# The end of a layer norm: the bias stored early, the scaled rows added to it by accumulating transfers

**Trace summary.** How to read it: one execution, slowest core, us unless ns; L and a number is a source line. 1 busy time by engine, 2 the same in 40 slices (tenths; PEclk the granted TensorE clock), 3 DMA queues, 4 the chain that set the end, 5 groups by cost and what they waited for, 6 DMA issues and landing times.

```text
span 274.0 us, 4349 instructions; the slowest of 8 cores (271.6 to 274.0 us)
## 1 busy us (share of the span) xinstructions
PE 263.2 (96%) x1728; PEld 239.9 (88%) x1728; DVE 170.2 (62%) x254; ACT 134.5 (49%) x252; POOL 28.5 (10%) x38
## 2 busy tenths in 40 slices
PE   8979999999999999999999999999999999999990
PEld 8658899999888999988889999988889998899870
DVE  0337760797999924452996915452987819478636
ACT  2455830858667404442855325433756338363520
POOL 0430000000320500002002200002004000000300
PEclk9999999999999999999999999999999999999996
DMA  5989955130774203000370204000394104002002
GB/s 97 273 296 233 355 123 208 50 108 0 138 263 138 79 0 123 32 0 2 116 243 25 79 0 150 7 2 0 111 331 193 56 2 154 0 2 77 2 0 77
DMA packets 8947, 28.39 MB, mean 104 GB/s; under 512 B 992, under 2 KB 1888, under 8 KB 8928
## 3 DMA queue, kind: packets, MB, share of 16 engines
q1 hardware_dynamic: 8928, 28.12, 33.0%
HBM read 27.59 MB, written 0.52 MB: 103 GB/s over the span
## 4 chain that ended last, share of the span: by engine, by line
PE 90%; DMA 4%; DVE 2%; SPq 1%; ACT 1%; issue 0%; DVEq 0%; ACTq 0%
PE ps L454 33%; PE ps L394 30%; PE ps L478 8%; PE ps L554 5%; PE ps L515 5%; PE ps L569 4%; PE ps L531 4%; DMA x_raw<-in_xT 4%; SPq L326 1%; PE ps L492 1%; DVE x_raw L928 1%; DVE x_lo L780 0%; DVE x_raw L950 0%; ACT x_hi L610 0%; ACT q_own L610 0%
## 5 line engine op out<-in xcount | busy, mean ns | idle before, releaser
L454 PE MATMUL ps<-w_hi,x_hi 128*128 128x256 f32 x256 | 72.9, 285 | 0.0
L454 PE MATMUL ps<-w_hi,x_lo 128*128 128x256 f32 x256 | 72.4, 283 | 0.0
L454 PE MATMUL ps<-w_lo,x_hi 128*128 128x256 f32 x256 | 72.3, 283 | 0.0
L454 PEld LDWEIGHTS ps<-w_lo,x_hi 128*128 128x128 f32 x256 | 49.0, 191 | 0.5
L454 PEld LDWEIGHTS ps<-w_hi,x_hi 128*128 128x128 f32 x256 | 49.0, 191 | 0.5
L454 PEld LDWEIGHTS ps<-w_hi,x_lo 128*128 128x128 f32 x256 | 49.0, 191 | 0.0
L394 PE MATMUL ps<-x_hi,w_hi 128*128 128x512 f32 x112 | 43.8, 401 | 2.1 <-ACT x_hi L610 2.1
L394 PE MATMUL ps<-x_lo,w_hi 128*128 128x512 f32 x112 | 42.6, 392 | 0.0
L394 PE MATMUL ps<-x_hi,w_lo 128*128 128x512 f32 x112 | 42.6, 391 | 0.0
L787 DVE TENSOR_TENSOR w_lo<-w_raw,w_hi 128x1024 fp32r<-128x1024 f32 x30 | 35.7, 1225 | 9.5 <-ACT w_hi L610 9.4
L610 ACT ACTIVATE w_hi<-w_raw 128x1024 fp32r<-128x1024 f32 (+2 forms) x37 | 36.1, 1015 | 6.7 <-DMA w_raw<-in_w_k 4.4
(11 more groups left out here) (96 smaller groups left out, 415.7 us busy)
## 6 DMA issues: line engine op xcount, KB each, us to landing
w_raw<-in_w_qg SPq DMA_DIRECT2D x16, 512.0 KB, 5.0
w_raw<-in_w_v SPq DMA_DIRECT2D x8, 512.0 KB, 8.7
w_raw<-in_w_out SPq DMA_DIRECT2D x8, 512.0 KB, 6.6
x_raw<-in_xT SPq DMA_DIRECT2D x7, 512.0 KB, 8.8
w_raw<-in_w_k SPq DMA_DIRECT2D x6, 512.0 KB, 5.0
x_raw<-in_xT SPq DMA_DIRECT2D x2, 256.0 KB, 6.6
x_raw<-in_xT_own SPq DMA_DIRECT2D x1, 512.0 KB, 8.6
x_raw<-in_ln_g SPq DMA_DIRECT2D x1, 512.0 KB, 7.5
```

Of the source, the lines that this page charges most:

```text
L454: mm = nc.tensor.matmul(ps[:, PROJ[kt // 2 % 2], at:at + V_COLS], x, w, start=(k == 0 and product == 0), stop=(k == KT - 1 and product == 2))
```

**Starting point.**

| what | us |
|---|---|
| time, median of 2 runs | 275.26 (274.81 to 275.72) |
| the profiled execution, its own time | 275.93 |
| its span on the slowest core (core 4) | 274.0 |
| spans of the 8 cores | 271.6 to 274.0 |
| TensorE busy | 263.2 (96%) |
| VectorE busy | 170.2 (62%) |
| ScalarE busy | 134.5 (49%) |
| GpSimd busy | 28.5 (10%) |
| 16 DMA engines, mean share | 33.0% |

**Reference program.**

```python
def layer_norm(x, g, b):
    xf = x.astype(jnp.float32)
    mu = jnp.mean(xf, axis=-1, keepdims=True)
    var = jnp.mean(jnp.square(xf - mu), axis=-1, keepdims=True)
    y = (xf - mu) * lax.rsqrt(var + LN_EPS) * g + b
    return y
...
    proj = jnp.einsum('bsd,de->bse', x, w_in)
    q, k, v, g = jnp.split(proj, 4, axis=-1)
    q, k, v = split_heads(q), split_heads(k), split_heads(v)
    o = stick_breaking_attention(q, k, v)      # DEPTH is 1: the only mixer
    o = o.transpose(0, 2, 1, 3).reshape(B, S, MIX_WIDTH)
    y = jnp.einsum('bse,ed->bsd', o * jax.nn.silu(g), w_out)
    return layer_norm(DEEPNORM_ALPHA * x + y, ln_g, ln_b)
```

**Change tried.** The rows of ln_b are written to the output early in SyncE's queue, from DRAM to DRAM, behind the loads of the layer norm's parameters and ahead of the loads of w_out. At the end VectorE scales columns 0 to 511 by r with a tensor_scalar, and ScalarE columns 512 to 1023 with an activation Copy whose scale is r. GpSimd adds each half to the output with an accumulating transfer. The load of ln_b into SBUF stays, though nothing reads it now.

```diff
-STORES = (slice(0, HALF), slice(HALF, 3 * DM // 4), slice(3 * DM // 4, DM))
...
             sp.dma_start(res, x_own).then_inc(ln_loaded, 16)
+
+            sp.dma_start(out, ln_b.broadcast_to([P, DM])).then_inc(seeded, 16)
             for e in (3, 4, 0, 1, 2, 5, 6, 7):
...
-            for n, cols in enumerate(STORES):
-
-                sp.wait_ge(normed, n + 1)
-                sp.dma_start(out[:, cols], y[:, cols]).then_inc(stored, 16)
-            sp.wait_ge(stored, 16 * len(STORES))
+            sp.wait_ge(seeded, 16)
+            sp.wait_ge(stored, 16 * len(HALVES))
...
             nc.scalar.activation(moments[:, 3:4], moments[:, 2:3], ACT.Sqrt).then_inc(root_done, 1)
 
+            act.wait_ge(centered, 1)
+            act.wait_ge(root_inverse, 1)
+            nc.scalar.activation(y[:, HALF:DM], y[:, HALF:DM], ACT.Copy, scale=moments[:, 4:5]).then_inc(normed[1], 1)
...
             chain(nc.vector.reciprocal(r, sd), lambda: center(2, 1))
-            chain(nc.vector.tensor_scalar(c, var_eps, r, r, ALU.mult, ALU.mult), lambda: center(3, 1))
+            chain(nc.vector.tensor_scalar(c, var_eps, r, r, ALU.mult, ALU.mult), lambda: center(3, 1).then_inc(centered, 1))
             chain(nc.vector.tensor_scalar(c, c, -0.5, 1.5, ALU.mult, ALU.add))
-            chain(nc.vector.tensor_tensor(r, r, c, ALU.mult))
-            for cols in STORES:
-                nc.vector.scalar_tensor_tensor(y[:, cols], y[:, cols], r, ln_par[:, 1, cols], ALU.mult,
-                                               ALU.add).then_inc(normed, 1)
+            nc.vector.tensor_tensor(r, r, c, ALU.mult).then_inc(root_inverse, 1)
+
+            dve.wait_ge(root_inverse, 1)
+            nc.vector.tensor_scalar(y[:, 0:HALF], y[:, 0:HALF], r, None, ALU.mult).then_inc(normed[0], 1)
...
                 if step == "gate" and p < PAIRS - 1:
                     gate(pool, nc.gpsimd, p)
+
+            pool.wait_ge(seeded, 16)
+            for h in HALVES:
+                cols = slice(h * HALF, (h + 1) * HALF)
+
+                pool.wait_ge(normed[h], 1)
+                nc.gpsimd.dma_start(out[:, cols], y[:, cols], accum_op=ALU.add).then_inc(stored, 16)
```

More of the change, by code:

```diff
@@ L249, in stick_breaking_rows @@
         root_done = sem("root_done")
-        normed = sem("normed")
+        normed = [sem(f"normed{h}") for h in HALVES]
+        centered = sem("centered")
+        root_inverse = sem("root_inverse")
+        seeded = sem("seeded")
         stored = sem("stored")
@@ L927, in center @@
                 h, at = divmod(cols.start, HALF)
-                nc.vector.scalar_tensor_tensor(y[:, cols], ps[:, YB[h], at:at + parts * DM // 4], mean,
-                                               ln_par[:, 0, cols], ALU.subtract, ALU.mult)
+                return nc.vector.scalar_tensor_tensor(y[:, cols], ps[:, YB[h], at:at + parts * DM // 4], mean,
+                                                      ln_par[:, 0, cols], ALU.subtract, ALU.mult)
             m = moments
```

**Estimate beforehand.** TensorE bounds the kernel almost to its end, the change acts behind it: scaling 0.9 us sooner, two GpSimd issues of 1.1, landing 3.0, end 1.8 later. Stated: 276.6 us, 8 in 10 between 274.4 and 279.0.

**Outcome.** Run time went up by 1.4%.

| | before | after |
|---|---|---|
| time, median | 275.58 us (10 runs) | 279.52 us (11 runs) |
| ratio to before | | 1.0143, 95% interval 1.0123 to 1.0164 |
| span of the slowest core in the profile | 274.0 us | 277.2 us |
| end of the inverse root to the end of the span, median of 8 cores | 4.31 us | 7.84 us |

The change costs 3.9 us, and 3.5 of them lie in the last row of the table; no run says where the other 0.4 lie. Up to there the kernel runs as it did: TensorE is busy for 263.1 us (263.2 before), and on the slowest cores the statistics start at 266.4 us (266.8 before). Each median takes in one disturbed run, of 304.99 us before and of 297.13 us after, and the ratio leaves both out.

The account below looks back on a forecast made before the run.

Parts of the forecast that it names:

- What bounds the change: Behind the last matmul (266.7 us of 274.0): a chain of small steps, unchanged up to the inverse root at 269.84.
- The shorter scaling: After the inverse root: ScalarE 0.60 us, VectorE 0.75 at most, both halves ready at about 270.6, 0.9 us sooner.
- The early store at no cost: Early in SyncE's queue: storing ln_b (512 KB) delays the loads of w_out, whose eight transfers have slack; counted 0.
- GpSimd's issues: After the scaling: two transfers through GpSimd, one behind the other, 1.1 us each, the second out at 272.5.
- The landing of an accumulating transfer: After the last issue: reading output rows, adding and writing takes 3.0 us instead of 2.2, landing at 275.5.
- The sum itself: Whole tail: last landing at 275.5, the end 0.3 behind it, 1.8 us later than before; stated time 276.6 us.
- The allowance for a first use: GpSimd's path at the end: first use may cost more; nothing in the centre, 2 us in the upper end.
- The strongest way to the other side: At the end: GpSimd issues in 0.5 us, addition costs nothing, last landing starts by 271.5, time 274.3; no chance given.

**Why the prediction was wrong.**

The forecast was 276.6 us in a range of 274.4 to 279.0; the kernel took 279.52. The direction and the place were right. The size was a third of the real one: 1.3 us over the 275.26 us then known for the kernel before, against 3.9 us measured.

**The main cause.** Adding in the transfer is what slows the kernel. With the addition alone taken out of the changed kernel (plain transfers, still from GpSimd) it took 276.28 us: 3.2 of the 3.9 us were gone. The stretch from the end of the inverse root (VectorE's last small step before the scaling) to the end of the span fell from 7.84 to 5.00 us. About 0.7 of these 2.8 us were in GpSimd's issue of the two transfers (1.91 to 1.25 us) and 2.2 between the end of the second issue and the end (4.77 to 2.58 us). Landing, the time from an issue until the data have arrived, fell from 4.8 to 2.6 us for each.

**What bounds the change: right.** The forecast placed everything behind the last matmul, in the chain from the inverse root to the last landing. That stretch grew from 4.31 to 7.84 us and TensorE's busy time didn't change.

**The shorter scaling: right in the sum, in part by luck.** Both halves were to be ready 0.76 us after the inverse root; they were after 0.81 us. VectorE, which was to be the last with 0.75 us at most, took 0.48; ScalarE, put at 0.60, took 0.72 and was the last. With both halves stored plainly by SyncE the stretch was 3.89 us (4.31 before), and the kernel took 275.01, a gain that its interval (0.9961 to 1.0016) doesn't separate from none. The gain was small, and spent at once.

**The early store at no cost: right.** Put alone into the kernel before, it took 275.59 us against 275.45. It landed after 11.6 us there, and the loads of w_out behind it in 8.7 us instead of 6.6, but no matmul waited for them.

**GpSimd's issues: the size nearly right, the wait before them missed.** Two transfers at 1.1 us each were assumed, 2.2 us; they took 1.91. But the forecast had the second out at 272.5 with the halves ready at 270.6, and 270.6 + 2.2 is 272.8: it let GpSimd begin 0.3 us before the half that it waits for. GpSimd began 0.65 us behind VectorE's half, where SyncE needed 0.09. The second transfer was out 3.07 us after the inverse root instead of the 2.66 of the forecast (272.5 - 269.84). The step from SyncE to GpSimd as a whole, with plain transfers, added 1.1 us to the stretch.

**The landing of an accumulating transfer: the step that failed.** The forecast took a plain store's 2.2 us and put 0.8 on it for "read, add, write". It treated the addition as a latency, one more trip to memory, when it is throughput. The landing was 4.8 us. From the end of the last issue to the end of the span it had been 2.03 us before; 3.3 were forecast and 4.65 measured. The profile shows why: the DMA engines were nearly full for almost 4 us at 78 to 168 GB/s, where the plain stores of the kernel before ran at 331 GB/s in a full microsecond. Their packets took 62 us of engine time (share of the queue x 16 engines x span) with the addition and 22 with plain transfers from GpSimd, for the same 512 KB. With half the bytes in as many packets they took 35 us, landing fell to 3.5 us, and the kernel took 278.30. With one transfer in place of two, half the packets and GpSimd's work nearly halved, the kernel still took 279.20. So most of the time went with the bytes that were added.

**The sum itself.** Its terms gave an end 1.8 us later, which over 275.26 is 277.1, while the time stated was 276.6. That half microsecond had no ground. With 277.1 as the middle and the same width, the range would have ended at 279.5, almost at the result. Of the 2.9 us by which the forecast was low, 1.4 lie in the landing, 0.4 in GpSimd's issue and the wait before it, and 0.5 in this slip. 0.3 is the difference between the two medians of the kernel before (275.26 and 275.58), and the rest lies outside the stretch and stays open.

**The allowance for a first use: spent on the wrong item.** The range kept 2 us for GpSimd's first transfer. With GpSimd's path used once, by a plain transfer 58 us before the end, the kernel took 279.26 us, and the wait and issues at the end were about 0.2 us shorter. The room was needed, but for the addition.

**The strongest way to the other side** was a quick GpSimd and an addition at no cost, 274.3 us. In its first half, plain transfers did take GpSimd only about 0.63 us each, but with the wait before them and a slightly longer landing its path added 1.1 us to the stretch. The addition, put at nothing in the second half, added 2.8.

**What to carry to other kernels.**

An accumulating transfer isn't a store with a little more latency: here each byte of it held the DMA engines nearly three times as long as a plain one (62 us of engine time against 22), so at the very end of this kernel, where nothing covers the wait for the last byte, it is cheaper to let VectorE add (0.77 us for 512 columns with the addition, 0.48 without) than to let the transfer do it. By the Trainium skill, "DMA: Bandwidth & Descriptors", section "SWDGE vs HWDGE vs iDMA", only GpSimd can issue an accumulating transfer; no run here tried another engine. Moving plain transfers from SyncE to GpSimd alone cost another 1.1 us at the end. A price without a row should be bounded from both views, as a latency and as a rate, and the range should reach the worse of the two; and the time stated must be the one that the sum gives.

**What the runs showed of the hardware.**

- An addition in the transfer cost mostly by the byte: landing was 4.8 us for 256 KB and 3.5 us for 128 KB in as many packets, against 2.6 us for 256 KB without it. Whether the second read of the output or the addition itself is the slow part stays open: the page of the profile counts 28.12 MB read from memory with the addition and without, so the read of the output rows doesn't show there. All eight cores add at the end of their spans, which differ by no more than 2.2 us, and no run tells a limit of one core's DMA engines from one of the memory that the cores share.
- The addition also made GpSimd's work longer: 1.91 us for two transfers in 288 packets against 1.25 us in 160. That part went with the packets: half the bytes in 288 packets left it at 1.91, and all bytes in 144 packets took 1.01.
- GpSimd started a transfer 0.57 to 0.65 us after the instruction that it waited for had ended, SyncE 0.09 us. An earlier use of the path took off less than 0.1 us.
- VectorE scaled 512 columns by a scalar for each partition in 0.48 us, where the old scaling with an added row took 1.54 us for 1024 (0.77 for 512). ScalarE took 0.72 us for its 512 columns from SBUF to SBUF; the row used in the forecast, 0.60 us, read its tile from PSUM.
